# Weight loads in pairs of 2 MB, six small loads as one, and two fewer unread matmuls before the last sums

## What was changed

The weights lie in memory as 84 blocks of 128 partitions by 16 KB, two loads side by side, and each block is one DMA into two neighbouring slots, with one semaphore for the pair. The DMA waits for both slots. The six small inputs are columns of one array and one DMA. `HOLD`, the number of unread matmuls ahead of the last gather's sums, is 2 instead of 4.

```diff
-BUSY, HOLD = 8, 4
+BUSY, HOLD = 8, 2
...
+    small_d = dram("small", [P, SMALL["end"]])
+    weights_d = dram("weights", [len(LOADS) // 2, P, 2 * D])
+    late_d = dram("w_ada_late", [KD - G2_FIRST, P, D])
...
-        slots = [at(f"slot{s}", [P, PART_K, CH], slot_at[s]) for s in range(SLOTS)]
-        slots_ada = [at(f"slot_ada{s}", [P, D], slot_at[s]) for s in range(SLOTS)]
+        slot_pairs = [at(f"slot_pair{i}", [P, 2, PART_K, CH], slot_at[2 * i]) for i in range(SLOTS // 2)]
+        slots = [slot_pairs[s // 2][:, s % 2, :, :] for s in range(SLOTS)]
...
-            for n, name in enumerate(LOADS):
+            for n in range(0, len(LOADS), 2):
                 s = SLOT[n]
-                before = [m for m in range(n) if SLOT[m] == s]
-                if before:
-                    await_used(sp, before[-1])
-                elif s >= 8:
+                for slot in (s, s + 1):
+                    last = [m for m in range(n) if SLOT[m] == slot]
+                    if last:
+                        await_used(sp, last[-1])
+                if s >= 8 and not last:
                     sp.wait_ge(job_done, JOB["pu7" if s < 12 else "hv1"] + 1)
-                dst = slots[s][:, :, :]
-                sp.dma_start(dst.rearrange("p k c -> p (k c)") if name[0] in ADA else dst, load_src(name)
-                             ).then_inc(slot_in[s], 16)
+                sp.dma_start(slot_pairs[s // 2][:, :, :, :].rearrange("p i k c -> p (i k c)"), weights_d[n // 2]).then_inc(pair_in[s // 2], 16)
...
-                    pool.dma_start(gathered[s][:, :], ada_d[G2, j]).then_inc(gathered_in[s], 16)
+                    pool.dma_start(gathered[s][:, :], late_d[j - G2_FIRST]).then_inc(gathered_in[s], 16)
...
-            act.dma_start(c_raw[:, :], c_d).then_inc(c_in, 16)
-            for dst, src in ((wg[:, :, :], wg_d), (first[:, :], first_d), (b_own[:, :], b_own_d), (b_k[:, :], b_k_d),
-                             (conv_w[:, :, :], conv_w_d), (conv_b[:, :], conv_b_d), (valid[:, :], valid_d)):
+            act.dma_start(small[:, :], small_d).then_inc(c_in, 16)
+            for dst, src in ((wg[:, :, :], wg_d), (b_own[:, :], b_own_d)):
                 act.dma_start(dst, src).then_inc(small_in, 16)
...
             def loaded(name):
-                pe.wait_ge(slot_in[SLOT[LOAD[name]]], 16 * (USE[LOAD[name]] + 1))
+                pe.wait_ge(pair_in[SLOT[LOAD[name]] // 2], 16 * (USE[LOAD[name]] + 1))
                 return slots[SLOT[LOAD[name]]]
```

More of the change, by code:

```diff
@@ L133 @@
 assert len(JOB) == len(JOBS)
+assert all(n % 2 == SLOT[n] % 2 and SLOT[n - n % 2] // 2 == SLOT[n] // 2 for n in range(len(LOADS)))
 BANK_USES = {name: sum(BANK[other] == BANK[name] for other in JOBS[:JOB[name]]) for name in JOBS}
@@ L156 @@
 ROUND = float(2 ** 23)
+SMALL = {"c": 0, "conv_w": KD, "conv_b": KD + 24, "b_k": KD + 32, "valid": KD + 32 + HEADS, "first": KD + 33 + HEADS,
+         "end": KD + 34 + HEADS}
 class Order:
@@ L184, in build_layer @@
     x_halo_d = dram("x_halo", [HALO, D])
[L185 to L188, removed]
+    small_d = dram("small", [P, SMALL["end"]])
+    weights_d = dram("weights", [len(LOADS) // 2, P, 2 * D])
+    late_d = dram("w_ada_late", [KD - G2_FIRST, P, D])
     b_ada_d = dram("b_ada", [NC, 6, CH])
-    in_d = dram("w_in", [len(IN_CHUNKS), PARTS, P, PART_K, CH])
-    kt_d = dram("w_kt", [PARTS, P, HEADS, CH])
     wg_d = dram("w_gate", [P, KD, 32])
@@ L194, in build_layer @@
     b_v_d = dram("b_v", [1, HEADS * DV])
-    b_k_d = dram("b_k", [DK, HEADS])
     b_gate_d = dram("b_gate", [16, 1])
-    conv_w_d = dram("conv_w", [P, 3, 8])
-    conv_b_d = dram("conv_b", [P, 8])
     norm_d = dram("norm_w", [HEADS * DV])
-    out_w_d = dram("w_out", [NC, PARTS, P, PART_K, CH])
-    wq_d = dram("w_q", [NC, PARTS, P, PART_K, CH])
     sk_d = dram("subkeys", [P, 2 * PH, NK])
@@ L329, in build_layer @@
         cols = const("cols", [P, NT, 3, 2, HEADS])
-        cond, c_raw = const("cond", [P, KD]), const("c_raw", [P, KD])
+        small = const("small_sb", [P, SMALL["end"]])
+        cond, c_raw = const("cond", [P, KD]), small[:, 0:KD]
         sc1_c, sh1_c = const("sc1_c", [P, KD]), const("sh1_c", [P, KD])
-        conv_w, conv_b = const("conv_w_sb", [P, 3, 8]), const("conv_b_sb", [P, 8])
-        first = const("first_sb", [P, 1])
-        valid, b_k, b_gate = const("valid_sb", [P, 1]), const("b_k_sb", [P, HEADS]), const("b_gate_sb", [P, 1])
+        conv_w = small[:, SMALL["conv_w"]:SMALL["conv_b"]].rearrange("p (i k) -> p i k", i=3)
+        conv_b, b_k = small[:, SMALL["conv_b"]:SMALL["b_k"]], small[:, SMALL["b_k"]:SMALL["valid"]]
+        valid, first = small[:, SMALL["valid"]:SMALL["first"]], small[:, SMALL["first"]:SMALL["end"]]
+        b_gate = const("b_gate_sb", [P, 1])
         stat, mv, rstd = const("stat", [P, 5, 4, 6]), const("mv", [P, 5, 2]), const("rstd", [P, 5])
@@ L355, in build_layer @@
         c_in = sem("c_in")
-        slot_in = [sem(f"slot_in{s}") for s in range(SLOTS)]
+        pair_in = [sem(f"pair_in{i}") for i in range(SLOTS // 2)]
         slot_free = [sem(f"slot_free{s}") for s in range(SLOTS)]
@@ L399, in build_layer @@
         block = ctx.enter_context(nc.Block())
[L401 to L409, removed]
         def await_used(eng, n):
@@ L753, in _ @@
             dve.scalar_tensor_tensor(shift[:, :], mv[:, :, 0], -1.0, rstd[:, :], ALU.mult, ALU.mult).then_inc(norm_asked, 1)
-            dve.wait_ge(small_in, 16 * 7)
+            dve.wait_ge(c_in, 16)
+            dve.wait_ge(small_in, 16 * 2)
             dve.wait_ge(b_gate_in, 16 * 4)
@@ L1306, in _ @@
             finish(mm)
-            pe.wait_ge(small_in, 16 * 7)
+            pe.wait_ge(small_in, 16 * 2)
             out = claim("gates")
@@ L1570 @@
         "x_nat": x.reshape(NT, P, D),
-        "c": np.asarray(c)[0].reshape(KD, P).T,
         "w_ada": np.asarray(w_ada)[0].reshape(KD, P, 6, D).transpose(2, 0, 1, 3),
@@ L1578 @@
         "b_v": b_in[None, V_COL:V_COL + HEADS * DV],
-        "b_k": b_in[K_COL:K_COL + CH].reshape(HEADS, DK).T,
         "b_gate": b_in[GATE_COL:, None],
-        "conv_w": np.asarray(conv_w)[0].reshape(3, 8, P).transpose(2, 0, 1),
-        "conv_b": np.asarray(conv_b)[0].reshape(8, P).T,
         "norm_w": np.asarray(mlstm_norm_w)[0],
@@ L1589, with load @@
     }
+    w_ada, w_in, w_kt, w_out, w_q = (shared.pop(name) for name in ("w_ada", "w_in", "w_kt", "w_out", "w_q"))
+    shared["w_ada_late"] = w_ada[G2, G2_FIRST:]
+    def load(chunk, q):
+        if chunk in ADA:
+            return w_ada[ADA_V[chunk], q]
+        if chunk == "kt":
+            return w_kt[q].reshape(P, D)
+        if chunk in IN_CHUNKS:
+            return w_in[list(IN_CHUNKS).index(chunk), q].reshape(P, D)
+        return (w_out if chunk.startswith("out") else w_q)[int(chunk[-1]), q].reshape(P, D)
+    shared["weights"] = np.stack([load(*name) for name in LOADS]).reshape(len(LOADS) // 2, 2, P, D).transpose(0, 2, 1, 3).reshape(len(LOADS) // 2, P, 2 * D)
     shared = {name: np.ascontiguousarray(a) for name, a in shared.items()}
+    every = [np.asarray(c)[0].reshape(KD, P).T, np.asarray(conv_w)[0].reshape(24, P).T, np.asarray(conv_b)[0].reshape(8, P).T,
+             b_in[K_COL:K_COL + CH].reshape(HEADS, DK).T]
     maps = []
@@ L1598 @@
             shared, x_halo=np.ascontiguousarray(x[np.clip(near, 0, T - 1)]),
-            valid=beside.reshape(P, 1), first=np.full((P, 1), own[0], np.float32)))
+            small=np.concatenate(every + [beside.reshape(P, 1), np.full((P, 1), own[0], np.float32)], 1)))
     r = run_bass_kernel_spmd(build_layer(), maps, core_ids=list(range(NCORES)))
```

## What the kernel has to compute

```python
mod = silu(c) @ w_ada + b_ada                 # (2048) @ (2048, 6*2048)
sh1, sc1, g1, sh2, sc2, g2 = jnp.split(mod, 6, axis=-1)
u = LN(x) * (1 + sc1) + sh1
y = mixer(u, w_in, b_in, conv_w, conv_b, norm_w, w_out)   # conv group and bidirectional mLSTM
x = LN_1(ALPHA * x + g1 * y)
u = LN(x) * (1 + sc2) + sh2
qh = (u @ wq).reshape(T, 8, 2, 128)           # product keys, 16 experts per head
act = gelu(einsum('pd,phkd->phk', u, pu[expert]))
y = einsum('phk,phkd->pd', gate * act, pv[expert])
x = LN_2(ALPHA * x + g2 * y)
```

## Where the time went without the edit

| quantity | value |
| --- | --- |
| time, median of 3 runs (lowest to highest) | 932.73 us (931.08 to 936.51) |
| the profiled execution's own time | 933.72 us |
| its span on the slowest core | 932.2 us |
| spans of the 8 cores | 923.8 to 932.2 us |
| TensorE busy | 683.2 us (73%) |
| VectorE / ScalarE / GpSimd busy | 310.1 / 212.5 / 188.6 us |
| bytes moved by DMA on that core | 306.34 MB in 46300 packets, mean 329 GB/s |
| median time from issue to landing of a 1 MB load | 18.7 us (w_in) to 27.0 us (w_q) |
| share of the chain that ended last | PE 40%, DMA 32%, DVE 11%, issue 10% |

### Profiler output for the unedited kernel

The page is one execution under the profiler, slowest core; times in us unless marked ns, Lnnn a source line. Parts: engine busy times, 40 slices in busy tenths (PEclk is TensorE's granted clock), DMA queues, the critical chain, the costliest instruction groups (busy, mean ns, idle before and its releaser), DMA issues.

```text
span 932.2 us, 10216 instructions; the slowest of 8 cores (923.8 to 932.2 us)
## 1 busy us (share of the span) xinstructions
PE 683.2 (73%) x3468; PEld 328.9 (35%) x3468; DVE 310.1 (33%) x615; ACT 212.5 (23%) x423; POOL 188.6 (20%) x171
## 2 busy tenths in 40 slices
PE   0665659789999999999785992454624649989984
PEld 0321015456535652223222330443624417333431
DVE  4101001301331111000123268998889994000003
ACT  1720041300001101012002112988809203100000
POOL 4000000000000000000000032887313382445510
PEclk9986568769887887899775775777766869999998
DMA  8999999999999999999999999999999999999992
GB/s 264 344 335 343 342 334 334 342 340 328 338 347 333 330 334 345 339 341 344 341 338 336 340 334 336 302 343 341 341 324 336 341 329 345 341 327 332 335 330 97
DMA packets 46300, 306.34 MB, mean 329 GB/s; under 512 B 8540, under 2 KB 8540, under 8 KB 9078
## 3 DMA queue, kind: packets, MB, share of 16 engines
q1 hardware_dynamic: 25005, 181.17, 57.5%
q0 software_dynamic: 19712, 122.55, 39.0%
q10 hardware_dynamic: 1532, 1.97, 0.7%
HBM read 325.21 MB, written 0.52 MB: 349 GB/s over the span
## 4 chain that ended last, share of the span: by engine, by line
PE 40%; DMA 32%; DVE 11%; issue 10%; POOL 4%; SPq 1%; DVEq 1%; ACT 1%; ACTq 0%; POOLq 0%
DMA slot<-w_ada 16%; PE ps L1247 10%; DMA gathered<-peer_v,index 7%; PE ps L1170 5%; DMA slot<-w_in 5%; PE ps L1389 4%; PE ps L1226 4%; DVE gathered L984 3%; PE ps L1532 3%; DMA gathered<-peer_u,expert 3%; POOL gathered L508 2%; PE ps L1341 2%; PE ps L1229 2%; DMA slot<-w_kt 2%; PE ps L1521 2%
## 5 line engine op out<-in xcount | busy, mean ns | idle before, releaser
L508 POOL DMA_INDIRECT gathered<-peer_u,expert x64 | 100.9, 1576 | 622.3 <-PE ps L1247 529.8
L1170 PE MATMUL ps<-slot,cond_pad 128*32 128x512 f32 x704 | 120.0, 801 | 68.5 <-DMA slot<-w_ada 68.4
L984 DVE SCALAR_TENSOR_TENSOR gathered<-gathered,u_twice 128x2048 f32<-128x2048 f32 x64 | 143.7, 2290 | 9.8 <-DMA gathered<-peer_u,expert 3.0
L1532 PE MATMUL ps<-gathered,w_slot 128*64 128x512 f32 x512 | 113.1, 594 | 12.0 <-DMA gathered<-peer_v,index 10.0
L516 POOL DMA_INDIRECT gathered<-peer_v,index x64 | 71.6, 1119 | 68.8 <-PE ps L1532 48.5
L1170 PEld LDWEIGHTS ps<-slot,cond_pad 128*32 128x32 f32 x704 | 21.3, 127 | 141.7 <-issue 141.1
L1532 PEld LDWEIGHTS ps<-gathered,w_slot 128*64 128x64 f32 x512 | 42.2, 137 | 81.9 <-issue 81.9
L656 ACT ACTIVATE hot<-iota,minus_id 128x128 f32<-128x128 f32 x176 | 53.2, 388 | 3.5 <-ACT hot L658 2.2
L723 DVE TENSOR_TENSOR mods<-ps,mods 128x512 f32<-128x512 f32 x6 | 4.2, 692 | 123.1 <-PE ps L1170 122.3
L1121 DVE TENSOR_TENSOR z<-ps,g_row 128x512 f32<-128x512 f32 x2 | 1.4, 682 | 129.4 <-PE ps L1532 129.4
L1497 PE MATMUL ps<-hot_e,hot 128*128 128x128 f32 x128 | 20.9, 333 | 29.3 <-ACTq L659 21.4
(11 more groups left out here) (292 smaller groups left out, 761.3 us busy)
## 6 DMA issues: line engine op xcount, KB each, us to landing
slot<-w_ada SPq DMA_DIRECT2D x88, 1024.0 KB, 20.4
slot<-w_in SPq DMA_DIRECT2D x44, 1024.0 KB, 18.7
slot<-w_out SPq DMA_DIRECT2D x16, 1024.0 KB, 22.0
slot<-w_q SPq DMA_DIRECT2D x16, 1024.0 KB, 27.0
gathered<-w_ada POOLq DMA_DIRECT2D x8, 1024.0 KB
xn<-x_nat SPq DMA_DIRECT2D x4, 1024.0 KB, 11.7
slot<-w_kt SPq DMA_DIRECT2D x4, 1024.0 KB, 18.4
sk_t<-subkeys ACTq DMA_DIRECT2D x1, 1024.0 KB, 11.1
```

The costliest lines, as they stand in the source:

```text
L508: pool.indirect_dma_start(gathered[s][:, :], None, pu_d[:, :], bass.IndirectOffsetOnAxis(ap=expert[:, j:j + 1], axis=0)).then_inc(gathered ...
L984: dve.scalar_tensor_tensor(gathered[s][:, :], gathered[s][:, :], 1.0, u2_twice[:, :], ALU.mult, ALU.mult, accum_out=dots[:, j:j + 1]).then ...
L1170: mm = pe.matmul(ps[32 * c:32 * c + 32, ADA_BANK, :], cond_pad[:, k, :], w[:, c, :], start=k == 0, stop=k == KD - 1)
L1532: mm = pe.matmul(outs[c], w_slot[:, chunk, :], gathered[s][:, c * CH:(c + 1) * CH], start=chunk == CHUNK_ORDER[0], stop=chunk == CHUNK_ORD ...
```

## On the chip

The kernel now needs 0.66% less time.

| kernel | median | lowest to highest | runs |
| --- | --- | --- | --- |
| before | 932.65 us | 930.29 to 936.51 | 9 |
| changed | 926.83 us | 925.47 to 928.44 | 9 |

The changed kernel takes 0.9934 of the time of the kernel before, 95% interval 0.9920 to 0.9948, or 5.8 us less. On a second chip, beside other kernels, it took 926.03 us against 930.13 (0.9959, 0.9943 to 0.9975), 4.1 us less. The gain is sure, its size only to within about 2 us.

What follows compares the result with a forecast made beforehand. The prediction took the kernel as bound by DMA bandwidth almost to its end. From 932.7 us it took 1.85 (tail), 1.3 (small packets) and 1.0 (longer rows) and added 0.3 (losses): about 929 us, range 921 to 935.

Steps and rivals of the forecast that it cites:

- four terms: Whole kernel: tail 1.85 us, packets 1.3 us and longer rows 1 us saved, losses 0.3 us added.
- The bound: Almost to the kernel's end: DMA bandwidth sets the time, so the long stretch shortens only if a byte gets cheaper.
- Two unread matmuls: Tail: two fewer save 1.85 us, all reaching the end unless the last gather lands after 915.96 us.
- Fewer small packets: DMA queues: 2064 fewer small packets at about 10 ns each, over 16 engines, save 1.3 us.
- Longer rows: Weight stream on q1: rows twice as long may save on each large packet; put at 1 us, nothing if memory sets the rate.
- Gaps from waiting for two slots: Where TensorE takes 6.66 us for two loads and DMA needs 6.2: waiting transfers could open gaps, costing 0.3 us.
- The strongest way to end slower: Changes of stage: waiting for both slots drains the queue and 16 KB rows run no faster, 938 us; slower by over 0.5%: 0.10.

## Looking back

### Why the prediction was right in its direction, and where it was off

The forecast was 929 us from four terms; measured were 926.8. It gave 0.48 to a time within 0.5% of before and 0.42 to one faster by more; the gain was 0.66%, and 0.41% on a second chip. The main cause of the gain: the weights come in packets of 16 KB in place of 8 KB, in a kernel whose DMA engines are never idle. With the same order in memory but rows of 8 KB, on the same chip, the kernel took 928.0 us in place of 926.0, and the mean of its cores' spans was 924.2 us in place of 920.7. The second cause is the tail: two unread matmuls fewer ahead of the last sums, 1.6 to 1.8 us.

- **The bound.** The forecast took the whole stretch to be bound by DMA, so that it shortens only if a byte gets cheaper. That held. With the loads waited for by pairs but rows of 8 KB, TensorE's granted clock on core 0 from 25 to 520 us was 0.86 in place of 0.78 (mean of the cores 0.85 and 0.80), and the rate was still 339 GB/s on that core and the time 928.5 us against 930.4.
- **Two unread matmuls, forecast 1.85 us.** From the last gather's last packet to the end it took 17.3 us before, 15.7 us in the changed kernel, and 17.5 us with the four matmuls put back in the changed kernel: 1.6 to 1.8 us. The step was to read when the last gather was in from the bytes of the last slice. It gave 914.1 us, and the packet records of that core have 915.1, still ahead of the 915.96 us at which the four passes that were kept would end.
- **Fewer small packets, forecast 1.3 us.** The price was right: 9 ns each in the packet records, forecast 10. That was partly luck, as it came from a share of 0.7% that the page rounds to a tenth of a percent, or 7 us either way in a difference of 11 us, which allows 3 to 16 ns. And the gain did not show. With 84 transfers of 8 KB rows the kernel took 928.1 us and with 168 of them 928.5; both are 1.9 to 2.3 us below before, of which the matmuls are 1.7. What is left for small packets, joined small loads and pair waits together is 0.2 to 0.6 us, which is within the noise; by the mean of the cores' spans, 924.0 and 924.2 us against 924.4 with the two matmuls alone taken from the kernel before, it is 0.2 to 0.4 us.
- **Longer rows, forecast 1 us.** This is the term that was mis-sized. Unhindered, an 8 KB packet of q1 takes 309 ns and a 16 KB packet 611 ns, so 7 ns go with each packet that is gone; 10752 packets over 16 engines make 4.7 us, as an estimate. Averaged over all, with the waiting in it, 8 KB took 386.6 ns before and 383.7 ns after, 2.9 ns less, and 21504 x 2.9 / 16 = 3.9 us. That pair alone proves little, as the other kernels with 8 KB rows had 383.2 to 385.3 ns and those with 16 KB rows 380.4 to 383.0. The firm figures are from one chip: taking the rows back to 8 KB with the same order in memory cost 2.0 us of the time (928.01 against 926.03) and 3.5 us of the mean span, with 385.3 ns for 8 KB against 383.0. On another chip the changed kernel with its four matmuls kept was 4.6 us below before, small packets and pair waits included. So the term is 2 to 4 us, and not 1. The forecast doubted it because memory and not the engines might set the rate, in which case it gives nothing. The doubt was half right: a packet takes 386.6 ns on average and 309 at best, so engines do wait for something else, but longer packets were still worth something. That the fixed cost of a packet is the reason rests on this agreement in size; no run shows it by itself.
- **Gaps from waiting for two slots, forecast 0.3 us.** TensorE now waits for data up to 3.7 us at a time between 286 and 400 us, but the DMA share from 300 to 400 us is 1.00. The price on the end was not seen.
- **The strongest way to end slower** was a queue drained at the changes of stage. The lowest slice between the first and the last is at 322 GB/s, against 302 before, so it did not come.

The Trainium skill, HBM Reference, section "Specifications (TRN2)", gives about 358 GB/s for each core when both cores of a pair stream. The page of the profile agrees with that as a bound: HBM was read at 349 GB/s over the span before and at 352 after. By that figure some 9 GB/s, 2.6%, were left before the change, as an estimate; the change took 3 of them.

Still open: where in the range of 2 to 4 us the longer rows lie on a given chip, and why 168 transfers of 16 KB rows over even and odd partitions took 922.3 us, better than 84 over all partitions (926.0 and 926.8 on other chips; 926.6 with four unread matmuls on the same chip, which leaves about 2.6 us unexplained).

### What to carry to other kernels

In a kernel bound by DMA from end to end, ask what a byte costs: two neighbouring rows put together in memory so that one packet moves 16 KB instead of 8 gave 0.2 to 0.4% here, while halving the number of transfers at 1 MB and 2 MB gave nothing that could be measured. Price a term by what the smallest unit takes at its unhindered best against its double, and not by a total rate, which hides it; here that gave 4.7 us, somewhat above the 2 to 4 measured. Read the mean of the cores' spans beside the slowest core's time: it scattered less and told 8 KB rows from 16 KB rows by 3.5 us where the time told them by 2.0. And measure an effect of 2 us on the same chip as its control: the kernel before alone lay 2.5 us apart from chip to chip (932.65 and 930.13).

### What the runs showed of the hardware that was not expected

- **Half of the partitions, and which half.** Transfers of 64 rows of 16 KB ran at 215 to 217 GB/s when they filled partitions 0 to 63 or 64 to 127, and at 340 to 344 GB/s when they filled the even or the odd ones; the kernels took 1227.4 and 922.3 us. A 16 KB packet took 1200 ns against 758 ns. The Trainium skill, SBUF — State Buffer, section "Door 1: The DMA port swizzle", says that partitions 0 to 63 reach 8 of 16 ports and puts their ceiling at about 218 GB/s; the trace agrees, at 215 to 217. The same page, section "Can I just issue two DMAs to hit both halves?", says that only a transfer over all 128 partitions reaches all ports. The run with even and odd partitions differs from that wording: each of its transfers names 64 partitions only, and it ran at full rate. By the page's map those 64 touch all 16 ports.
- **With loads by pairs the granted clock was higher.** From 25 to 520 us the mean of the cores was 0.80 of the full clock before and 0.82 with two unread matmuls fewer as the only change; in seven executions of kernels with loads by pairs at the full rate of the DMA it was 0.83 to 0.85, though single cores overlap (0.78 to 0.85 and 0.80 to 0.87). Over whole runs on one chip the means were 0.830 before, 0.828 with the two matmuls alone, and 0.834 and 0.839 by pairs. It bought no time, as the data set the pace, and why it is so was not tested.
- **The sums over the gathers can become bound by TensorE.** At a clock of 1.00 it does 96 passes in 20 us and keeps up with the gathers; at 0.81, on two cores of one execution with two unread matmuls fewer as the only change, it did 78, and those cores needed 24.0 and 24.3 us from the last gather to the end where the other six needed 15.4 to 15.9.
